# Three layer-norm groups of batch 1 one stage earlier, two more places for columns of y, and another order and place for the square of the residual

### Which function is being tuned?

```python
def even_mixer(h, ...):                       # layer 0
    q, k, v, ga, pu, gb = split(h @ w_in)
    att = moba_attention(rope(q), rope(k), v) * silu(ga)
    pool = multiscale_pool(pu, ...) * silu(gb)
    return concat([att, pool]) @ w_out

def odd_mixer(h, ...):                        # layer 1
    su, gc, ca, cb, gd = split(h @ w_in)
    y = s5_ssm(su, ...)                       # state space, 32 groups of channels
    ya, yb = split(y @ glu_w + glu_b)
    ssm_out = ya * sigmoid(yb) * silu(gc)
    conv_out = silu(layernorm(depthwise_conv(ca * sigmoid(cb)))) @ pw * silu(gd)
    return concat([ssm_out, conv_out]) @ w_out
```

### What was edited?

There are three parts. The order of the items of layer 0's output stage changes: `outa`, `outy` of the first half and `n1e` now stand ahead of `tr1` and of the second half's `out`. The square in `n1e` is written to a part of `prep` instead of to `hb`, so that the wait for the transposes of two tiles before goes from ScalarE's square to VectorE's `n1`. In layer 1 the first groups of batch 1's layer norm move into phase 6, all four column loads of batch 1's y are issued there (the last two into new places in `buf[1]`), and what is left of the layer norm is spread over the first 0.6 of its stretch of phase 7 instead of 0.8. Three semaphores are merged into one or dropped to make room for two more.

```diff
@@ out_items
     for tt in range(19):
         if tt < 16:
             L.append(("out", l, b, tt, 0))
+        if 0 <= tt - 1 < 16:
+            L.append(("outa", l, b, tt - 1))
+        if l == 0 and tt < 16:
+            L.append(("outy", b, tt, 0))
+        if l == 0 and 0 <= tt - 1 < 16:
+            L.append(("n1e", b, tt - 1))
         if l == 0 and tt >= 3:
             L.append(("tr1", b, tt - 3))
-        if 0 <= tt - 1 < 16:
-            L.append(("outa", l, b, tt - 1))
         if tt < 16:
-            L += [("out", l, b, tt, 1)]
-            if l == 0:
-                L += [("outy", b, tt, 0)] + ([("n1e", b, tt - 1)] if tt else []) + [("outy", b, tt, 1)]
-            L += [("outn", l, b, tt)]
+            L += [("out", l, b, tt, 1)] + ([("outy", b, tt, 1)] if l == 0 else []) + [("outn", l, b, tt)]
             if l == 0 and tt % 4 == 3 and tt // 4 < 2:
                 L.append(("mixl", b, tt // 4 + 2))
         if l == 0 and 0 <= tt - 1 < 16:
-            L += ([("n1e", b, 15)] if tt == 16 else []) + [("n1", b, tt - 1)]
+            L.append(("n1", b, tt - 1))
     return L
@@ tail_items
-        if c < 2:
+        if c < 2 and b == 0:
             L.append(("yl", b, c + 2))
@@ schedule
     sc += [("phase", 6)]
-    sc += spread(tail_items(0), ssm_items(1) + [("yl", 1, 0), ("yl", 1, 1)], 0.0, 0.95)
+    ln = ln_items(1)
+    k = ln.index(("la", 1, 2)) + 1
+    sc += spread(tail_items(0), ssm_items(1) + [("yl", 1, c) for c in range(4)] + ln[:k], 0.0, 1.0)
     sc += [("phase", 7), ("gl", 1, 3)]
     tail = tail_items(1)
+    ln = ln[k:]
     k = tail.index(("ya", 1, 3, 3)) + 1
-    sc += spread(tail[:k], ln_items(1), 0.0, 0.8) + [("snl", 1, 0), ("snl", 1, 1)] + tail[k:]
+    sc += spread(tail[:k], ln, 0.0, 0.6) + [("snl", 1, 0), ("snl", 1, 1)] + tail[k:]
@@ places for y
         ynat = [buf[0][:, 8192 + 2048 * i:10240 + 2048 * i].rearrange("p (c t) -> p c t", c=4) for i in range(2)]
+        ynat += [buf[1][:, 2048 * i:2048 * i + 2048].rearrange("p (c t) -> p c t", c=4) for i in range(2)]
@@ SyncE, yl
                         if n < 2:
                             made(e, ("gc", 1, 2 * n + 1, 3))
+                        elif n >= 6:
+                            e.wait_ge(v_cw, 64)
+                            e.wait_ge(y_mm, 64)
+                            e.wait_ge(c_mm, 64)
                         else:
                             made(e, ("ya", (n - 2) // 4, 3, (n - 2) % 4))
-                        e.dma_start(out=ynat[n % 2], in_=y_d[b, :, c * 512:(c + 1) * 512].rearrange("(a p) t -> p a t", a=4)).then_inc(y_ld[n % 2], 16)
+                        e.dma_start(out=ynat[n - 4 if n >= 6 else n % 2], in_=y_d[b, :, c * 512:(c + 1) * 512].rearrange("(a p) t -> p a t", a=4)).then_inc(y_ld[n - 4 if n >= 6 else n % 2], 16)
@@ ScalarE, n1e
                         e.wait_ge(o_x, i + 1)
-                        if i >= 2:
-                            made(e, ("tr1", (i - 2) // 16, (i - 2) % 16))
+                        if i:
+                            e.wait_ge(n1_sq, i)
                         else:
-                            made(e, ("tr", 1, 14 + i))
-                        e.activation(out=hb[tt % 2][:], in_=yv[tt % 2], func=AF.Square, scale=1.0 / 32, accum_out=nst[:, 3 * i:3 * i + 1]).then_inc(n1_sq, 1)
+                            made(e, ("st", 3, 3))
+                        e.activation(out=prep[:, 5120:6144], in_=yv[tt % 2], func=AF.Square, scale=1.0 / 32, accum_out=nst[:, 3 * i:3 * i + 1]).then_inc(n1_sq, 1)
@@ VectorE, n1
                         e.wait_ge(n1_rs, i + 1)
+                        if i >= 2:
+                            made(e, ("tr1", (i - 2) // 16, (i - 2) % 16))
+                        else:
+                            made(e, ("tr", 1, 14 + i))
                         e.scalar_tensor_tensor(out=hb[tt % 2][:], in0=yv[tt % 2], scalar=nst[:, 3 * i + 2:3 * i + 3], in1=gv2, op0=ALU.mult, op1=ALU.mult).then_inc(n1_hb, 1)
```

More of the change, by code:

```diff
@@ L549, in build @@
         ast_s = [sem(f"ast_s{i}") for i in range(2)]
-        q_sq, q_stm, q_dv, q_pl, q_bias, k_sum, k_bar, g_sel = [
-            sem(k) for k in ("q_sq", "q_stm", "q_dv", "q_pl", "q_bias", "k_sum", "k_bar", "g_sel")]
+        q_sq, q_dv, q_pl, q_bias, k_sum, q_km, g_sel = [
+            sem(k) for k in ("q_sq", "q_dv", "q_pl", "q_bias", "k_sum", "q_km", "g_sel")]
         a_s, a_p, a_pv, xy_out, z_out, rz_done, a_mul, a_out = [
@@ L570, in build @@
         mt_ld = [sem(f"mt_ld{i}") for i in range(5)]
-        v_mm, v_p, v_a, v_w, v_cw, y_mm, y_out, c_mm, c_cp, c_sq, c_st, l_c = [
-            sem(k) for k in ("v_mm", "v_p", "v_a", "v_w", "v_cw", "y_mm", "y_out", "c_mm", "c_cp", "c_sq", "c_st", "l_c")]
+        v_mm, v_p, v_a, v_w, v_cw, y_mm, y_out, c_mm, c_cp, c_sq, c_st = [
+            sem(k) for k in ("v_mm", "v_p", "v_a", "v_w", "v_cw", "y_mm", "y_out", "c_mm", "c_cp", "c_sq", "c_st")]
         yst_s = [sem("yst_s0"), sem("yst_s1")]
@@ L576, in build @@
         gl_ld = [sem(f"gl_ld{i}") for i in range(4)]
-        y_ld = [sem("y_ld0"), sem("y_ld1")]
+        y_ld = [sem(f"y_ld{i}") for i in range(4)]
         sn_ld = [sem("sn_ld0"), sem("sn_ld1")]
@@ L1030, in _ @@
                         u = it[1]
-                        e.wait_ge(q_stm, u + 1)
+                        e.wait_ge(q_km, 2 * u + 1)
                         e.wait_ge(s_ini, 6)
@@ L1036, in _ @@
                         u = it[1]
-                        e.wait_ge(k_bar, u + 1)
+                        e.wait_ge(q_km, 2 * u + 2)
                         room(e, it)
@@ L1218, in _ @@
                         if k == "yb" and m == 0:
-                            e.wait_ge(y_ld[n % 2], 16 * (n // 2 + 1))
+                            e.wait_ge(y_ld[n - 4 if n >= 6 else n % 2], 16 if n >= 6 else 16 * (n // 2 + 1))
                             if n == 0:
@@ L1224, in _ @@
                         for q in range(4):
-                            ins = e.matmul(rb(it), lhsT=gluw[:, q, o:o + 128], rhs=ynat[n % 2][:, q, :], start=(q == 0), stop=(q == 3))
+                            ins = e.matmul(rb(it), lhsT=gluw[:, q, o:o + 128], rhs=ynat[n - 4 if n >= 6 else n % 2][:, q, :], start=(q == 0), stop=(q == 3))
                         ins.then_inc(sd_mm, 1)
@@ L1312, in _ @@
                         if (b, m, c) == (0, 0, 0):
-                            e.wait_ge(l_c, 1)
+                            e.wait_ge(l_dv, 1)
                         n = T_ORD[it]
@@ L1563, in _ @@
                         if u and c == 0:
-                            e.wait_ge(q_stm, u)
-                            e.wait_ge(k_bar, u)
+                            e.wait_ge(q_km, 2 * u)
                         e.tensor_reduce(out=stat[:, c:c + 1], in_=rb(it), axis=AX.X, op=ALU.max).then_inc(r_free[BANK[it]], 1)
@@ L1574, in _ @@
                         e.tensor_tensor(out=statm[:].rearrange("p (a c) -> p a c", a=4), in0=stat[:].unsqueeze(1).broadcast_to([128, 4, 4]),
-                                        in1=mask4[:].unsqueeze(2).broadcast_to([128, 4, 4]), op=ALU.mult).then_inc(q_stm, 1)
+                                        in1=mask4[:].unsqueeze(2).broadcast_to([128, 4, 4]), op=ALU.mult).then_inc(q_km, 1)
                     elif k == "bias":
@@ L1591, in _ @@
                             made(e, ("gate", u - 1))
-                        e.tensor_scalar(out=kbar[:], in0=kb32[:], scalar1=1.0 / 256, scalar2=None, op0=ALU.mult).then_inc(k_bar, 1)
+                        e.tensor_scalar(out=kbar[:], in0=kb32[:], scalar1=1.0 / 256, scalar2=None, op0=ALU.mult).then_inc(q_km, 1)
                     elif k == "gate":
@@ L1688, in _ @@
                             e.wait_ge(g_ld, 32)
-                            e.tensor_scalar(out=glubh[:], in0=glub[:, 4:8], scalar1=0.5, scalar2=None, op0=ALU.mult).then_inc(l_c, 1)
+                            e.tensor_scalar(out=glubh[:], in0=glub[:, 4:8], scalar1=0.5, scalar2=None, op0=ALU.mult)
                         if c % 2 == 1:
```

### Where does the old version spend its time?

How to read it: one execution, slowest core, us unless ns; L and a number is a source line. 1 busy time by engine, 2 the same in 40 slices (tenths; PEclk the granted TensorE clock), 3 DMA queues, 4 the chain that set the end, 5 groups by cost and what they waited for, 6 DMA issues and landing times.

```text
span 1645.0 us, 26885 instructions; the slowest of 8 cores (1631.2 to 1645.0 us)
## 1 busy us (share of the span) xinstructions
PE 1376.4 (84%) x7672; PEld 647.0 (39%) x7672; DVE 912.2 (55%) x1451; ACT 714.0 (43%) x1174; POOL 459.0 (28%) x516
## 2 busy tenths in 40 slices
PE   3588799879999999777898998759989878888596
PEld 1244344334434443333344343325545344444243
DVE  2475344345435433467456665766556777666843
ACT  2555345456644454456332333652223543234522
POOL 2223244423223433333244422430000400113223
PEclk9789899979999999889799999989999999899998
DMA  9368733673334112656453543767996895998368
GB/s 202 111 113 181 135 77 72 110 159 105 98 95 88 55 31 54 152 188 205 140 142 107 140 134 132 251 211 211 232 229 171 212 261 160 231 235 194 103 108 123
DMA packets 177150, 244.96 MB, mean 149 GB/s; under 512 B 23112, under 2 KB 124232, under 8 KB 176752
## 3 DMA queue, kind: packets, MB, share of 16 engines
q1 hardware_dynamic: 119520, 151.13, 30.4%
q0 software_dynamic: 21136, 45.97, 19.5%
q10 hardware_dynamic: 36352, 46.15, 10.1%
HBM read 181.36 MB, written 87.85 MB: 164 GB/s over the span
## 4 chain that ended last, share of the span: by engine, by line
PE 51%; DVE 13%; DMA 11%; issue 11%; ACT 5%; POOL 4%; ACTq 2%; SPq 2%; DVEq 1%; POOLq 0%
PE pR L995 13%; PE pR L1140 10%; DMA buf<-cs 4%; PE pXY L1097 4%; PE pR L1120 4%; PE pS L1069 4%; PE pR L1007 3%; DVE buf L709 2%; POOL ost L1872 2%; DMA out<-prep 2%; PE pZ L1100 1%; PE pS L1074 1%; DVE tb L1766 1%; DMA mix<-rp 1%; DVE Zs L1628 1%
## 5 line engine op out<-in xcount | busy, mean ns | idle before, releaser
L995 PE MATMUL pR<-hT,Wr 128*128 128x512 bf16 x1280 | 311.0, 392 | 32.6 <-DVE buf L1525 9.3
L1140 PE MATMUL pR<-hT,buf 128*128 128x512 bf16 x1120 | 265.8, 388 | 20.8 <-DVE t L1707 13.7
L1438 ACT ACTIVATE PTt<-pS,biasb 128x1024 bf16<-128x1024 f32 (+3 forms) x160 | 158.0, 988 | 153.4 <-PE pS L1074 94.1
L995 PEld LDWEIGHTS pR<-hT,Wr 128*128 128x128 bf16 x1280 | 121.6, 100 | 180.7 <-issue 63.5
L1140 PEld LDWEIGHTS pR<-hT,buf 128*128 128x128 bf16 x1120 | 109.4, 100 | 147.9 <-issue 39.9
L1836 POOL TENSOR_TENSOR ul<-ul 128x526 f32<-128x526 f32 (+3 forms) x80 | 88.7, 1108 | 150.5 <-ACT ul L1420 127.4
L1295 ACT ACTIVATE tb<-pR 128x512 f32<-128x512 f32 x120 | 71.3, 596 | 133.8 <-PE pR L995 66.0
L1872 POOL TENSOR_TENSOR ost<-ost,half 128x1 f32<-128x1 f32 x64 | 63.6, 994 | 188.2 <-DVE ost L1656 187.7
L1120 PE MATMUL pR<-Wr 128*128 128x512 bf16 x352 | 91.7, 414 | 23.1 <-DVE prep L1641 20.4
L1458 ACT ACTIVATE prep<-pR 128x512 bf16<-128x512 f32 x82 | 48.9, 597 | 127.7 <-PE pR L1120 118.9
L1097 PE MATMUL pXY<-PTt,buf 128*64 128x512 bf16 (+3 forms) x640 | 92.6, 368 | 12.0 <-ACT PTt L1438 11.9
(11 more groups left out here) (274 smaller groups left out, 2466.3 us busy)
## 6 DMA issues: line engine op xcount, KB each, us to landing
xb<-x SPq DMA_DIRECT2D x64, 512.0 KB, 5.1
buf<-mat ACTq DMA_DIRECT2D x64, 320.0 KB, 5.2
out<-prep SPq DMA_DIRECT2D x32, 512.0 KB, 3.7
buf<-cs ACTq DMA_DIRECT2D x128, 128.0 KB, 6.0
Wr<-e_w POOLq DMA_DIRECT2D x40, 256.0 KB, 15.8
prep<-c_rope SPq DMA_DIRECT2D x16, 512.0 KB, 4.1
buf<-prep SPq DMA_DIRECT2D x256, 32.0 KB, 2.3
Wr<-mix SPq DMA_DIRECT2D x8, 1024.0 KB, 7.1
```

The costliest lines, as they stand in the source:

```text
L995: ins = e.matmul(rb(it), lhsT=w[:, q, :], rhs=hT[:, q, c * 512:(c + 1) * 512], start=(q == 0), stop=(q == 7))
L1140: ins = e.matmul(rb(it), lhsT=w1[n % 8][:, q, :], rhs=hT[:, q, c * 512:(c + 1) * 512], start=(q == 0), stop=(q == 7))
L1438: e.activation(out=PT[g % 2][:, :, off:512], in_=pS[:, :].rearrange("p (h t) -> p h t", h=2)[:, :, off:512], func=AF.Exp, scale=scale, bia ...
```

### What were the times without the change?

| | |
|---|---|
| time, median of three runs | 1647.74 us (1644.37 to 1651.74) |
| time of the profiled execution | 1646.55 us, its span on the slowest core 1645.0 us |
| spans of the eight cores | 1631.2 to 1645.0 us, granted clock 0.936 to 0.945 |
| busy share | TensorE 84%, VectorE 55%, ScalarE 43%, GpSimd 28% |
| output projection of layer 0, batch 0, with attention: 677 to 796 us | TensorE busy 88.99 of 119 us, VectorE 70.58, ScalarE 64.81 |
| output projection of layer 0, batch 1: 1010 to 1109 us | TensorE busy 67.46 of 99 us, VectorE 68.53, ScalarE 52.66 |
| second part of phase 6: 1400 to 1499 us | TensorE busy 85.19 of 99 us, VectorE 66.93, DMA share 0.94 |

### Did it help?

The kernel now needs 1.4% more time.

| | before | after |
|---|---|---|
| time, median of four runs | 1649.74 us | 1674.96 us (1673.51 to 1678.06) |
| ratio of the runs, 95% interval | | 1.0145 (1.011 to 1.0179) |
| time and span of the profiled execution | 1646.55 and 1645.0 us | 1673.51 and 1671.9 us |
| mean span of the eight cores | 1638.1 us | 1660.7 us |

The change made the kernel slower by 1.45%, about 24 us. The forecast was 1663 us in a range of 1640 to 1682.

The account below looks back on a forecast made before the run. Batch 1's output stage was taken as paced by a 5.44 us loop per tile across VectorE, ScalarE and GpSimd, not by TensorE. Terms: 1648 + 20 + 10 - 18 + 4 = 1664 us; predicted 1663 us, range 1640 to 1682.

Parts of the forecast that it names:

- the order of ScalarE's work in layer 0's output stage: Layer 0's output stage: transposes' copy and second half's square now stand behind the residual's square, lengthening the loop about 1.4 us.
- the 2.21 us in which ScalarE idled: Batch 1's output stage, before the residual's square: the copy and second half's square were said to run in this idle time.
- Batch 1's stage, 20 us predicted: Layer 0's output stage, batch 1: the loop of 5.44 us grows by about 1.4 us, over 15 tiles 20 us.
- Batch 0's stage, 10 us predicted: Layer 0's output stage, batch 0: same order among attention steps, partly covered by other waits, taken as 10 us lost.
- The way to the other side: Output stages: earlier square frees batch 0's banks, gaining 5 us; batch 1 loses only 5; 1634 us. Faster by over 0.5%: 0.15.
- The late stages, 14 us of gain predicted: Phases 6 and 7: 18 us back in phase 7 less 4 us given back in phase 6.
- 18 back in phase 7: Start of phase 7: three of eight norm groups leave VectorE, y's columns come earlier, the rest ends sooner; 18 us gained.
- 4 given up in phase 6: Phase 6: transfers near full (DMA share 0.94) and state-space work squeezed into less of it; 4 us lost.

### Why was the prediction right, and where it was not?

**The cause of the loss is the order of ScalarE's work in layer 0's output stage, as predicted.** The loop of a tile runs from VectorE's residual addition over ScalarE's square of the sum, VectorE's second half of the scaling and GpSimd's power back to the addition. The change put the copy of the transposes and the square of the second half behind the residual's square and so into the loop, which went from 5.44 to 6.64 us. (The prediction has them before in the 2.21 us in which ScalarE idled; they ran just ahead of that idle time, which changes nothing in the sum.) With the old order put back in the kernel after, the ratio to the kernel before fell from 1.0145 (1.011 to 1.0179) to 0.9926 (0.9901 to 0.995). With the order and the square's place alone on the kernel before it was 1.0133. With the copy moved out of the loop but the residual's square left ahead of the second half's, the loop was 5.72 us and the ratio 1.0017 (0.9999 to 1.0034): the loop shrank by the copy's own 0.9 us.

**Batch 1's stage, 20 us predicted.** The stretch grew by 17.1 us, from 90.1 to 107.2. The term was 1.4 us times 15; the loop grew by 1.2 us, because GpSimd's power, taken as unchanged, went from 1.63 to 1.46 us. It ends 0.4 us behind VectorE's `n1` in both kernels (1061.76 + 1.28 = 1063.04 against 1063.45 before, 1057.01 + 1.28 = 1058.29 against 1058.69 after); after the change it starts 0.22 us behind `n1` instead of 0.06, so less of it overlaps.

**Batch 0's stage, 10 us predicted.** It grew by 10.1 us, from 120.7 to 130.8. That size was a guess between nothing and 20, and its agreement is partly luck; the mechanism is the same, since in that stage, too, undisturbed tiles follow each other at 5.43 us before and 6.63 or 6.64 after. The way to the other side, an earlier square that frees the three banks of batch 0 sooner, did not occur: TensorE's wait there for the scaling went from 20.4 us in 10 waits to 26.2 us in 18.

**The late stages, 14 us of gain predicted (18 back in phase 7, 4 given up in phase 6): this is the step that failed, by its size.** With that part of the change alone the kernel took 0.9982 (0.9952 to 1.0011) of the time before, 3 us less (8 less to 2 more). Phase 7 did gain: the `yb` and `ya` stretch fell from 39.9 to 34.7 us and the 6.0 us wait for the normalised columns to 0.2, 11 us in all. TensorE's idle time there, from which the 18 us were taken, was in part waiting for VectorE's gated products, 9.8 us on core 7, and 6.1 us of these waits were left. But the state-space work did not end sooner (175.7 and 176.4 us of phase 6 up to its last `sy` matmul), although it was to be spread over less of the tail. Six half tiles of batch 0's output came behind it where there had been three, each 1.7 us of TensorE, with waits of 3.9 and 2.1 us for VectorE; so the stretch from there to the fourth tile of batch 1's `yb` and `ya` grew from 16.0 to 23.0 us, although the wait for y in it, 5 to 6 us, was gone. The forecast gave 4 us for that and 7 were measured, and it gave 18 for phase 7, where 11 were measured. Leaving the norm groups where they were, with the early loads of y and the tighter spread kept, gave the same time (0.9924 against 0.9926): the move of the three groups is worth nothing that these runs can measure. Why the state-space work did not end sooner was not tested by itself. TensorE's waits for its tables `cs`, which come by DMA, were 12.2 to 20.0 us before and 18.7 to 23.5 after on four cores, which fits a pace set by the transfers, but no run took the transfers away.

**What the prediction did not see at all** is that the change carried a gain in the same loop. The wait on the older transposes, moved to VectorE's `n1`, had been satisfied 2.8 us earlier in the tile looked at, yet with it `n1` starts a little later, behind GpSimd's power instead of ahead of it, and the power takes 0.55 us instead of 1.63. With that wait alone added to the kernel before, the loop was 4.90 us and the two stages 3.1 and 5.2 us shorter; in the kernel's time this is not clear of the noise (ratio 0.9975, 0.994 to 1.001). In the new order the gain is lost again, since `n1` there waits for nothing and starts right behind `outn`. So the new order costs more than the comparison with the kernel before shows: against the old order with that wait, batch 0's stage is 13.5 us longer and batch 1's 21.3.

The sum by the traces: 10.1 + 17.1 - 4.7 = 22.5 us, against 22.6 us by the mean span of the eight cores and 24 us by the ratio (0.0145 x 1650 us, the slowest core); the sum predicted was 16. The direction was right because the loop was worked out row by row. The time lay 12 us over the value given and inside the range, which was wide enough for the late gain to come out at a third of its size.

### What carries over to other kernels?

Where one item is moved ahead in a program order shared by all engines, write down the loop that sets the pace and count, for every engine in it, what now stands between its parts: an engine's idle time before an instruction is a place where other work is free, and the same work behind that instruction costs its full length in every turn. Moving work into the stage before paid nothing here, where the side work of that stage did not end sooner; look first at where its last instruction falls. A wait that costs the chain nothing can still change which of two engines starts first, so both kernels' timelines of the loop are worth a look even where the change there seems neutral.

### What was not expected of the hardware?

A power of 128 x 1 elements on GpSimd took 0.55 us when it started 0.01 or 0.02 us before VectorE's `scalar_tensor_tensor` of 128 x 1024 with two SBUF tensors, and 1.63 us when it started 0.06 us after it; started 0.22 us after, it took 1.46 us. In both later cases it ended 0.4 us after VectorE's instruction. VectorE's instruction took 1.28 us every time. The Trainium skill, page "SBUF — State Buffer", section "Who interferes with whom", says that a VectorE instruction with two SBUF inputs and a GpSimd instruction that reads SBUF contend, and that issue order decides which of them blocks. The trace agrees for GpSimd, whose power ends only once VectorE is done; it does not show the other half, since VectorE's 1.28 us is unchanged when GpSimd came first.
